# One pass of a two-direction recurrent scan: the state steps start one place earlier, and some PSUM copies go to VectorE

### Which function is being tuned?

```python
def step(s, inp):
    r_t, w_t, k_t, v_t, kk_t, a_t = inp
    sa = jnp.einsum('bhvk,bhk->bhv', s, -kk_t)
    s = (s * w_t[:, :, None, :] + sa[..., None] * (kk_t * a_t)[:, :, None, :]
         + v_t[..., None] * k_t[:, :, None, :])
    return s, jnp.einsum('bhvk,bhk->bhv', s, r_t)
```

### What was edited?

`begin4` goes away and a place `start` comes ahead of `begin0`. The twelve steps of the chain move one place up, so that chunk 0's X stands ahead of the L product of the pass. In the last chunk, K and Q stay at `F4` and S moves behind the squaring of level 4, to `W4`, with what ACT and DVE do after it. PE's wait for the last W of the pass before moves from X to chunk 0's Z. For the second pair of heads (`u` = 1), DVE in place of ACT copies FT; DVE copies tK for both pairs. ACT now takes both L ahead of both V. POOL adds the unit matrix for `u` = 1 behind its first `squares` of a pass.

```diff
-STATE_AT = {"begin0": (0, "X"), "begin1": (0, "Z"), "begin2": (0, "S"), "begin3": (1, "X"), "begin4": (1, "Z"), "F1": (1, "S"), "W1": (2, "X"),
-            "F2": (2, "Z"), "W2": (2, "S"), "F3": (3, "X"), "W3": (3, "Z"), "F4": (3, "S")}
+STATE_AT = {"start": (0, "X"), "begin0": (0, "Z"), "begin1": (0, "S"), "begin2": (1, "X"), "begin3": (1, "Z"), "F1": (1, "S"), "W1": (2, "X"),
+            "F2": (2, "Z"), "W2": (2, "S"), "F3": (3, "X"), "W3": (3, "Z"), "W4": (3, "S")}
+PRODUCTS_AT = {at: (c, "KQS" if step == "S" else step) for at, (c, step) in STATE_AT.items()} | {"F4": (3, "KQ"), "W4": (3, "S")}
...
 # TensorE
-                    AC[u].wait(pe, "tK", it)
+                    AC[u].wait(pe, "tB", it)
+                    DV[u].wait(pe, "tK", it)
...
-                AC[u].wait(pe, f"F{m}", it)
+                (AC, DV)[u][u].wait(pe, f"F{m}", it)
...
                     if c:
                         ACc[u].wait(pe, f"Sb{c - 1}", it)
                     else:
-                        DV[u].wait(pe, "W5", it)
                         ACc[u].wait(pe, "Sb3", it - 1)
...
                 elif step == "Z":
                     ACc[u].wait(pe, f"X{c}", it)
+                    if c == 0:
+                        DV[u].wait(pe, "W5", it)
...
 # ScalarE, forward(m, a)
+                u = 0
                 PE[u].wait(act, f"T{m - 1}", a[0])
                 AC[u].did(f"F{m}", act.activation(FT[u][:, :, :], pair[u][:, :, :], ACT.Copy))
...
 # VectorE, begin(r, a)
+                if r == 3:
+                    for u in U:
+                        PE[u].wait(dve, "tK", it)
+                        first = byK[u][b][:, :, :, 0, :].rearrange("p d c f -> p (d c) f")
+                        DV[u].did("tK", dve.tensor_copy(first, bank[u][3].rearrange("p (k f) -> p k f", f=HD)))
...
+            def forward(m, a):
+                u = 1
+                PE[u].wait(dve, f"T{m - 1}", a[0])
+                DV[u].did(f"F{m}", dve.tensor_copy(FT[u][:, :, :], pair[u][:, :, :]))
...
 # every engine, body(a, c)
-                for r in range(5):
+                states("start", c)
+                for r in range(4):
                     if a is not None:
                         begin(r, a)
                     states(f"begin{r}", c)
...
 # GpSimd
-                    start_solve(it)
+                    start_solve(0, it)
                 for chunk in range(4):
                     squares(4 * (it - 1) + chunk)
+                    if chunk == 0 and it <= LAST:
+                        start_solve(1, it)
```

More of the change, by code:

```diff
@@ L2345, in scan @@
         PE = [Steps(n.sem(f"pe_solve{u}"), ["L", "V"] + [f"{p}{d}" for p in FIRST_OF[u] for d in U] + ["tB", "tK"] + level_pe) for u in U]
-        AC = steps("act_solve", ["L", "V", "tB", "tK"] + [f"F{m}" for m in LEVELS])
-        DV = [Steps(n.sem(f"dve_solve{u}"), [f"{x}{d}" for p in FIRST_OF[u] for d in U for x in EVICTED[p]] + [f"W{m}" for m in LEVELS]) for u in U]
+        AC = [Steps(n.sem(f"act_solve{u}"), ["L", "V", "tB"] + ([] if u else [f"F{m}" for m in LEVELS])) for u in U]
+        DV = [Steps(n.sem(f"dve_solve{u}"), [f"{x}{d}" for p in FIRST_OF[u] for d in U for x in EVICTED[p]] + ["tK"] + [x for m in LEVELS for x in ([f"F{m}", f"W{m}"] if u else [f"W{m}"])]) for u in U]
         PO = steps("pool_solve", ["W0"])
@@ L2594, in states @@
             def states(at, c):
-                if c is not None and at in STATE_AT:
-                    chunk, step = STATE_AT[at]
-                    for part in ("KQS" if step == "S" else step):
+                if c is not None and at in PRODUCTS_AT:
+                    chunk, steps_ = PRODUCTS_AT[at]
+                    for part in steps_:
                         for u in U:
@@ L2623, in _, with begin @@
         def _(act):
-            def begin(u, r, a):
+            def begin(r, a):
                 it, b, _ = a
                 if r == 0:
[L2627 to L2632, removed]
-                elif r == 3:
[L2634 to L2641, removed]
+                    for u in U:
+                        PE[u].wait(act, "L", it)
+                        if it:
+                            PE[u].wait(act, "F5", it - 1)
+                        AC[u].did("L", act.activation(flat(L[u][:, :, :]), bank[u][2], ACT.Copy, scale=-1.0))
+                    for u in U:
+                        PE[u].wait(act, "V", it)
+                        AC[u].did("V", act.activation(flat(V[u][b][:, :, :]), bank[u][3], ACT.Copy))
+                elif r == 3:
+                    for u in U:
+                        PE[u].wait(act, "tB", it)
+                        first = byB[u][b][:, :, :, 0, :].rearrange("p d c f -> p (d c) f")
+                        AC[u].did("tB", act.activation(first, bank[u][2].rearrange("p (k f) -> p k f", f=HD), ACT.Copy, scale=-1.0))
+            def forward(m, a):
+                u = 0
                 PE[u].wait(act, f"T{m - 1}", a[0])
@@ L2765, in body @@
             def body(a, c):
-                for r in range(5):
+                states("start", c)
+                for r in range(4):
                     if a is not None:
-                        for u in U:
-                            begin(u, r, a)
-                    if c is None and r == 4:
+                        begin(r, a)
+                    if c is None and r == 3:
                         window(0)
@@ L2774, in body @@
                     if a is not None:
-                        for u in U:
-                            forward(u, m, a)
+                        forward(m, a)
                     if c is None and m == 2:
@@ L2920, in body @@
                         taps(0)
+                    if a is not None:
+                        forward(m, a)
                     states(f"F{m}", c)
@@ L2971, in add, with start_solve @@
                 return count
[L2973 to L2977, removed]
+            def start_solve(u, it):
+                DV[u].wait(pool, "W01", it)
+                own = blocks(W[u][it % 2])
+                PO[u].did("W0", pool.tensor_tensor(own, own, units, ALU.add))
             def squares(k):
```

### What does the profiler show before the change?

The page is one execution under the profiler, slowest core; times in us unless marked ns, Lnnn a source line. Parts: engine busy times, 40 slices in busy tenths (PEclk is TensorE's granted clock), DMA queues, the critical chain, the costliest instruction groups (busy, mean ns, idle before and its releaser), DMA issues. The chain is left out here.

```text
span 4037.8 us, 92958 instructions
## 1 busy us (share of the span) xinstructions
PE 3575.4 (89%) x39677; PEld 3108.8 (77%) x39677; DVE 2257.0 (56%) x4187; ACT 1976.0 (49%) x3279; POOL 1010.5 (25%) x1042
## 2 busy tenths in 40 slices
PE   5699999999968888888888588896699999999997
PEld 2578888888857777777777588674599999999987
DVE  3236666650025665666666655434676666767676
ACT  3346665551136766676777433332244434434454
POOL 1223333330023433343431255000011010101102
PEclk8799999999979999899999799897799999999999
DMA  5235555542175555555543475343366676766786
GB/s 175 69 118 175 177 182 170 176 158 73 65 152 113 107 114 123 117 117 111 118 109 85 140 237 157 124 158 123 100 205 208 200 223 197 208 212 208 233 284 226
DMA packets 696800, 630.44 MB, mean 156 GB/s; under 512 B 193026, under 2 KB 605508, under 8 KB 695364
## 3 DMA queue, kind: packets, MB, share of 16 engines
q1 hardware_dynamic: 647236, 512.98, 44.0%
q0 software_dynamic: 22688, 80.75, 6.9%
q10 hardware_dynamic: 26464, 30.77, 2.5%
HBM read 462.75 MB, written 161.50 MB: 155 GB/s over the span
## 5 line engine op out<-in xcount | busy, mean ns | idle before, releaser
L579 PE MATMUL moe_h<-moe_xt_hi,moe_w_hi 128*128 128x256 f32 x2048 | 582.8, 285 | 6.2 <-DVEq L58 3.4
L431 DVE TENSOR_TENSOR moe_w_lo<-moe_w_lo_whole,moe_w_hi 128x2048 fp32r<-128x2048 f32 x254 | 446.6, 1758 | 239.7 <-ACT moe_w_hi L647 194.4
L579 PE MATMUL moe_h<-moe_xt_lo,moe_w_hi 128*128 128x256 f32 x2048 | 580.3, 283 | 0.0
L579 PE MATMUL moe_h<-moe_xt_hi,moe_w_lo 128*128 128x256 f32 x2048 | 580.3, 283 | 0.0
L1966 PE MATMUL inward_pp<-u_u_hi,inward_w_hi 128*128 128x512 f32 (+1 forms) x1360 | 527.0, 387 | 20.0 <-POOL inward_w_lo L2127 20.0
L1966 PE MATMUL inward_pp<-u_u_lo,inward_w_hi 128*128 128x512 f32 (+1 forms) x1360 | 515.5, 379 | 0.0
L1966 PE MATMUL inward_pp<-u_u_hi,inward_w_lo 128*128 128x512 f32 (+1 forms) x1360 | 515.1, 379 | 0.0
L579 PEld LDWEIGHTS moe_h<-moe_xt_hi,moe_w_hi 128*128 128x128 f32 x2048 | 393.4, 192 | 17.7 <-issue 5.9
L579 PEld LDWEIGHTS moe_h<-moe_xt_lo,moe_w_hi 128*128 128x128 f32 x2048 | 393.6, 192 | 3.6
L579 PEld LDWEIGHTS moe_h<-moe_xt_hi,moe_w_lo 128*128 128x128 f32 x2048 | 393.5, 192 | 0.0
L1966 PEld LDWEIGHTS inward_pp<-u_u_hi,inward_w_hi 128*128 128x128 f32 x1360 | 256.9, 189 | 79.3 <-POOL inward_w_lo L2127 20.2
(11 more groups left out here) (386 smaller groups left out, 8494.2 us busy)
## 6 DMA issues: line engine op xcount, KB each, us to landing
moe_w_lo_whole<-in_moe_w SPq DMA_DIRECT2D x384, 512.0 KB, 5.3
scan_by_parity<-scratch_ops SPq DMA_DIRECT2D x144, 192.0 KB, 9.4
scan_over<-scratch_ops SPq DMA_DIRECT2D x72, 384.0 KB, 7.5
inward_w_lo_whole<-in_w_in SPq DMA_DIRECT2D x38, 512.0 KB, 4.6
scan_aq<-scratch_ops SPq DMA_DIRECT2D x36, 516.0 KB, 4.6
scratch_ops<-inward_ops_bk SPq DMA_DIRECT2D x72, 256.0 KB, 2.7
scratch_ops<-inward_ops_aq SPq DMA_DIRECT2D x72, 256.0 KB, 2.7
scratch_gates<-inward_out SPq DMA_DIRECT2D x64, 256.0 KB, 2.2
```

The source lines that it names most:

```text
L431: return nc.vector.tensor_tensor(x_lo, x, x_hi.bitcast(F32), ALU.subtract)
L579: mm = nc.tensor.matmul(hb[ft % 2][m][:, 0:CAP], w_, x_, start=(k == 0 and part == 0), stop=(k == KD - 1 and part == 2))
```

### How long did it take before?

| | |
|---|---|
| median of 3 runs | 4035.95 us (4035.62 to 4039.14) |
| the profiled execution | 4039.63 us, its span 4037.8 us |
| busy share of the span | PE 89%, PEld 77%, DVE 56%, ACT 49%, POOL 25% |
| the scan stage | about 1121 to 2240 us of the span |
| its 17 passes with solve and chain | 1187 to 2208 us |

### What was predicted before the run?

The prediction took PE, the busiest engine, and its waits for ACT, DVE and late instructions to bound the kernel. Its terms summed to -19 us, giving 4017 us against the median of 4035.95, own range 4002 to 4030, overall 3985 to 4046.

### What happened to the run time?

Faster: a run takes 0.55% less time than it did.

The changed kernel takes 4018.6 us (median of 20 runs), the kernel before 4041.1 us on the same chips; the ratio is 0.9945, 95% interval 0.9933 to 0.9958. So the change brings 0.55%, where 0.47% was forecast. Single runs of one kernel lie up to 0.5% from their median (0.7% in the first series of experiments), so the places are read from the traces and the verdicts from the intervals. The profiled execution took 4017.4 us, with a span of 4015.3.

The account below looks back on a forecast made before the run.

Parts of the forecast that it names:

- Z of chunk 1 for X: Chunk 1's Z: transposes now stand between X and Z, so PE's wait for ACT's X copy goes, -34.9 us.
- joint products for masks: Between the joint products: chunk 0's K, Q and S now stand there, so the wait for DVE's masks goes, -7.8 us.
- X of chunk 1 for the state: Chunk 1's X: waits 0.7 us a pass for ACT's scaled state, +9 us.
- level 1 for tK: Level 1: waits for DVE's tK copy behind `series` and `keep`, 0.7 us a pass, +12 us; bounds nothing to 1.5 us.
- levels, W and FT on DVE: Levels 2 and 4: DVE, without slack after taking FT, causes small waits, 0.4 us a pass, +7 us.
- end of the pass: Levels 4 and 5: W's 26.2 us wait goes, the last squaring waits 25.2 us for ACT's FT, together -9 us.
- given back to the fetch: During operand loads: half the time saved returns as longer waits for late instructions, +9 us, between 0 and +18.
- clock, and all else in PE's busy time: PE's clock: fewer falls to 0.50 after waits at Z, -6 us, between 0 and -12.
- under 1 us each: Sign in the list of waits: level 1 for tK and chunk 1's X for the state wait less than this.
- the fetch takes it back: Rival, during operand loads: late instruction blocks cancel the whole gain, 4032 us; chance 0.20.
- DVE as the bound: Rival, from chunk 0's Z to level 4's FT: DVE running 5% longer makes the kernel slower, 4048 us; chance 0.24.
- the hidden lag: Rival, tK and the levels: late instruction blocks cover DVE's waits and nothing is given back, 3983 us; chance 0.14.

Follow-up runs that it names:

- short addition: Changed kernel, but POOL's unit-matrix addition for the second pair covers 64 of 512 columns, the rest left out; ratio to the kernel before 0.9913.
- small loads: Kernel before and changed kernel, each with operand loads from the second pass on cut to one row; ratios to the uncut kernel before 0.9746 and 0.9688.
- tK first: Changed kernel, but DVE copies tK ahead of chunk 1's `series` and `keep`, right behind its masks; ratio to the kernel before 0.9908.
- places alone: Changed kernel with the moved chain places and divided S, but all FT and tK copies on ACT; ratio to the kernel before 0.9919.
- places alone, window late: Changed kernel with all FT and tK copies on ACT and the last chunk's `window` behind level 5's FT copies; 3982.1 us, ratio to the kernel before 0.9868.

### Why was the prediction right, and where it was off?

| term, us in the stretch | forecast | measured |
|---|---|---|
| Z of chunk 1 for X | -34.9 | -34.9 |
| joint products for masks | -7.8 | -6.5 |
| X of chunk 1 for the state | +9 | +10.7 |
| level 1 for tK | +12 | +24.6 |
| levels, W and FT on DVE | +7 | +4.4 |
| end of the pass | -9 | -8.4 |
| L for the aq load | 0 | -2.8 |
| given back to the fetch ("issue") | +9 | +0.3 |
| clock, and all else in PE's busy time | -6 | -11.6 |

These terms come to -24.2, the stretch has -24.1; the span is 22.5 us shorter, so +1.6 lies outside, where +2 was forecast.

**Right in mechanism and size:** both removed waits (the 1.3 us left at the joint products are for ACT's copy of L), the state's wait at X (14 times, up to 1.4 us), DVE's small waits in the levels, and the exchange at the pass end of W's 26.2 us for FT's (25.2 forecast, 26.2 measured).

**tK was mis-sized by two.** The order was walked rightly, but `series` was priced from the earlier trace rows, a place where POOL adds nothing. POOL starts its addition when the masks of the second joint product are done. Before, DVE had U there, with one operand in PSUM; the move of U one place up put the product of two SBUF operands there, and it takes 0.97 us longer (1.40 us in 17 passes against 0.43 in the last). The short addition shows it: without that, the wait is 7.3 us, under the 12 that were forecast. The 24.6 us are 1.45 in each pass, just inside the term's own bound of 1.5; the sign "under 1 us each" failed for it (up to 2.4 us) and for X (up to 1.4). The kernel before has the same effect in five passes, where the earlier trace rows has one without it: the product takes 0.88 to 0.89 us when POOL's TENSOR_TENSOR on `rest_modsum` runs beside it. The first two rows are such a place; the last two are the last pass of the changed kernel.

```profile
1530.88 0.99 POOL L2967 TENSOR_TENSOR rest_modsum<-rest_modsum,all_late 128x256 f32<-128x256 f32 x1
1531.27 0.88 DVE L2861 TENSOR_TENSOR scan_root<-scan_root,all_late 128x256 f32<-128x256 f32 x1
...
2194.16 0.85 POOL L3001 TENSOR_SCALAR all_consts<-all_late 128x256 int32<-128x256 f32 x1 [16.97 <-ACT all_late L2738]
2194.53 0.43 DVE L2875 TENSOR_TENSOR scan_root<-scan_root,all_late 128x256 f32<-128x256 f32 x1 [1.20 <-ACT scan_root L2739]
```

The Trainium skill states a rule for this in "SBUF — State Buffer", section "SBUF: two separate sides": VectorE and GpSimd share one port pair as an exclusive lock, which a VectorE instruction needs when both its inputs lie in SBUF, and the later one waits for the whole other instruction. The trace agrees for POOL's TENSOR_TENSOR: the product ends behind the addition, and the mask beside it, with one input in PSUM, keeps its 0.41 us. Beside POOL's TENSOR_SCALAR, which reads SBUF too, no wait for the whole instruction shows: in the last pass the product starts with 0.48 us of it left and is done in 0.43 us, and in the kernel before, at 1835.69, it takes 0.63 us with 0.80 left.

**Little or nothing was given back to the fetch.** "issue" is from the operand loads, as the earlier trace rows were read, but its total is the same before and after. Of the term's two cases the second ("if it hasn't yet been asked for, it comes earlier too") fits that; no run tells the two apart. The Trainium skill's rule ("Runtime: NRT & Kernel Launch", "Instruction fetch mechanics") gave this term as nothing (the 4007 us beside it are 4008 by the sum). The runs with small loads agree that the cost is hidden where the DMA engines have room (4.3 and 6.3 us); beside the loads it isn't (67).

**The clock term had the wrong sign.** With the loads the mean granted clock goes from 0.94 to 0.93. Without them it goes from 0.97 to 1.00, and PE's busy time falls by 35.4 us there while the waits rise by 5.2. In that run the new waits stand at their size (tK 24.0 us, up to 2.4; FT 28.5, up to 1.8) and the clock never falls, so by themselves they don't bring it down here; what does so beside the loads stays open. The seven windows of the earlier trace rows also leave out an eighth behind a wait of Z, 10.2 us at 0.50 from 1207.6.

The forecast had no term for what did make PE's busy time fall in the whole kernel. The list has 140 waits in the kernel before and 89 after. A squaring in one piece takes 1.16 us and its two halves 0.69 each, 0.22 more in all; 51 breaks at that price are 11.2 us, close to the 11.6. That is an estimate from rows, and no run tried it alone, but the other kernels, which differ in more than this, agree with it. Busy time (stretch less waits) times clock, by the table, is 797 to 803 us in the six kernels with 82 to 93 waits, 806 to 811 in the five with 107 to 117, and 814 to 818 in the three with 140 to 152. The two digits of the clock leave about 4 us open in each. The lower clock hides part of the fall, so the breaks need not be all of it.

So the total came out near in part by luck: the tK term (12.6 us too small) was offset by the fetch (8.7 too large) and PE's busy time (5.6 too little gained). The rivals: the fetch takes it back, fell; DVE as the bound, fell by "tK first", though with FT on DVE the division of S is what keeps it from being so at the pass end; the hidden lag was there in part (W and FT, 4.4 in place of 21.2), not for tK.

### What carries over to other kernels?

When a step moves one place, look also at what the other engines do beside the step that takes its old place, and take its duration from a row where the same neighbour runs. The longest of a group, and not one row, shows that there is such a neighbour (here 0.89 us where the row had 0.41). Work that stands ahead of a waiting instruction may fill that wait for nothing; count the engine's idle time there before moving the work behind. Try the parts of a change alone: here the places alone brought no less than places and copies together, and the kernel with the lowest time has all the copies back on ACT.

### What was unexpected?

- A product of two SBUF operands on DVE, 128x256, took 1.38 to 1.41 us in 17 of 17 passes beside POOL's addition of 1.28 us, and 0.43 to 0.44 beside one of 0.32 us. Copies out of PSUM beside the same addition kept their 0.68 to 0.69 us.
- Operand loads that don't appear in PE's list of waits cost the kernel before 104 us (2.5%): 63 us as late instructions on PE, and much of the rest in PE's busy time at the lower clock (33.2 us in the stretch).
- PE's busy time is not fixed by its work, and it doesn't follow the length of the waits. Moving `squares` added 27.6 us of waits and, at a lower mean clock, 19.4 us of busy time; but from the changed kernel to "places alone, window late" the waits fell by 48.2 us and the busy time rose by 14.3, at a lower mean clock too.
